# Weight slabs stored as four row groups: 8 KB reads in place of 32 KB reads in a hybrid attention and FFN layer

**Profiler page.** One profiled execution on the slowest core, in us unless ns is written; L12 is line 12 of the kernel. 1 busy time (PEld: TensorE's weight loads), 2 busy tenths in 40 slices (PEclk: granted clock), 3 DMA queues, 4 the chain that ended last, 5 costly groups with the idle time before them and its releaser, 6 DMA issues.

```text
span 1789.0 us, 21549 instructions; the slowest of 8 cores (1779.6 to 1789.0 us)
## 1 busy us (share of the span) xinstructions
PE 1619.8 (91%) x8194; PEld 772.1 (43%) x8194; DVE 482.5 (27%) x835; ACT 347.0 (19%) x692; POOL 258.9 (14%) x251
## 2 busy tenths in 40 slices
PE   0235879999999999998999999999999999999996
PEld 0223434445544454444444444444444444444442
DVE  0123232127525552225311122100221110220047
ACT  1033345025533231123200000011000000001124
POOL 1000000000000000233000044000252000450036
PEclk9999889999999999999999999999999999999998
DMA  9887965696569749552588435452345532355423
GB/s 180 152 188 133 206 147 95 106 150 114 97 114 159 129 81 231 118 94 48 112 148 136 77 71 109 81 95 40 67 83 94 95 64 55 71 95 94 73 82 153
DMA packets 19512, 198.29 MB, mean 111 GB/s; under 512 B 2908, under 2 KB 3412, under 8 KB 5588
## 3 DMA queue, kind: packets, MB, share of 16 engines
q0 software_dynamic: 12080, 159.59, 50.9%
q1 hardware_dynamic: 7332, 37.33, 6.0%
HBM read 348.10 MB, written 8.39 MB: 199 GB/s over the span
## 4 chain that ended last, share of the span: by engine, by line
PE 84%; DMA 10%; DVE 2%; ACT 1%; issue 1%; POOL 0%; SPq 0%; POOLq 0%; DVEq 0%; ACTq 0%
PE psf L378 59%; PE psf L640 14%; DMA xt<-xs 6%; DMA glagb<-gla_norm_g 3%; PE psf L630 3%; PE psf L610 2%; DMA slab<-w_in 2%; PE psf L385 1%; PE psf L453 1%; ACT junkbc L656 1%; PE psf L372 1%; PE psf L395 1%; DVE xn L895 1%; PE psf L411 0%; PE psf L404 0%
## 5 line engine op out<-in xcount | busy, mean ns | idle before, releaser
L378 PE MATMUL psf<-h2T,slab 128*128 128x512 bf16 x2688 | 582.0, 379 | 0.0
L378 PEld LDWEIGHTS psf<-h2T,slab 128*128 128x128 bf16 x2688 | 262.7, 98 | 319.3 <-issue 4.0
L640 PE MATMUL psf<-slab,hT 128*128 128x512 bf16 x1152 | 249.1, 379 | 0.0
L1260 POOL TENSOR_TENSOR xres<-xres,etmp 128x512 f32<-128x512 f32 x160 | 212.9, 1336 | 246.2 <-DVE etmp L1100 246.2
L378 PE MATMUL psf<-hxT,slab 128*128 128x512 bf16 x1024 | 225.1, 379 | 0.0
L881 ACT ACTIVATE sgate<-psf 128x512 bf16<-128x512 f32 x88 | 52.6, 598 | 779.6 <-PE psf L378 761.2
L1234 DVE TENSOR_TENSOR hT<-psf,sgate 128x512 bf16<-128x512 f32 x88 | 60.8, 691 | 481.3 <-PE psf L378 481.3
L1100 DVE TENSOR_TENSOR etmp<-psf,bc 128x512 f32<-128x512 f32 x160 | 110.0, 691 | 277.0 <-PE psf L640 174.0
L640 PEld LDWEIGHTS psf<-slab,hT 128*128 128x128 bf16 x1152 | 112.7, 98 | 135.9
L378 PEld LDWEIGHTS psf<-hxT,slab 128*128 128x128 bf16 x1024 | 99.4, 98 | 119.3 <-issue 4.3
L378 PE MATMUL psf<-slab,hxT 128*128 128x512 bf16 x512 | 115.1, 379 | 0.0
(11 more groups left out here) (182 smaller groups left out, 1007.2 us busy)
## 6 DMA issues: line engine op xcount, KB each, us to landing
slab<-w_mod POOLq DMA_DIRECT2D x24, 2048.0 KB, 16.9
slab<-w_ffn_gate POOLq DMA_DIRECT2D x11, 2048.0 KB, 15.0
slab<-w_ffn_up POOLq DMA_DIRECT2D x11, 2048.0 KB, 14.9
slab<-w_in POOLq DMA_DIRECT2D x9, 2048.0 KB, 26.9
slab<-w_ffn_down POOLq DMA_DIRECT2D x12, 1536.0 KB, 11.9
xt<-xs SPq DMA_DIRECT2D x16, 1024.0 KB, 21.9
slab<-w_conv POOLq DMA_DIRECT2D x8, 1536.0 KB, 20.5
xres<-xs SPq DMA_DIRECT2D x8, 1024.0 KB, 14.8
```

The source lines that it names most:

```text
L378: ins = pe.matmul(ps, lhsT=lhs(k), rhs=rhs(k), start=(k == 0), stop=(k == KC - 1))
L640: ins = pe.matmul(ps[:], lhsT=hT[:, c, t * 128:(t + 1) * 128], rhs=slab[:, c, :], start=(c == 0), stop=(c == nk - 1))
L1260: pool.tensor_tensor(out=x, in0=x, in1=etmp[added[0] % 2][:], op=ALU.add).then_inc(G.sem, G.tick("res", added[0]))
```

**Old kernel.**

| | before |
|---|---|
| time, median of 3 | 1818.0 us (1790.97 to 2073.76) |
| profiled execution, its own time | 1790.59 us |
| its span, slowest core | 1789.0 us (cores 1779.6 to 1789.0) |
| TensorE busy | 1619.8 us, 91% |
| VectorE, ScalarE, GpSimd busy | 482.5, 347.0, 258.9 us |
| slab queue (q0) | 12080 packets, 159.59 MB, 50.9% of 16 engines |
| SyncE's queue (q1) | 7332 packets, 37.33 MB, 6.0% |
| HBM read | 348.10 MB |

**Reference program.**

```python
mx = silu(c) @ w_mod + b_mod                 # six vectors of D; the same for c_ctx
sh1, sc1, gt1, sh2, sc2, gt2 = split(mx, 6)
hx = rms(x, norm1_g) * (1 + sc1) + sh1       # context tokens: same weights, c_ctx's vectors
q, k, v, g, lf, lb, cb, cc, cx = split_proj(hx @ w_in)    # 2048 -> 6176 columns
o = gla_bidir(q, k, v, log_sigmoid(lf @ w_gf + b_gf) / 16,
              log_sigmoid(lb @ w_gb + b_gb) / 16, s_f, s_b)   # two scans, chunked
mix = concat([rms(o) * gla_norm_g * silu(g), cb * conv3(cc * cx, conv_w)]) @ w_out
x = x + gt1 * mix
h2 = rms(x, norm2_g) * (1 + sc2) + sh2
x = x + gt2 * ((silu(h2 @ w_ffn_gate) * (h2 @ w_ffn_up)) @ w_ffn_down)
return rms(x, final_g)
```

**Modification.** Each slab is stored as four groups of its rows (`s`), one after another: the dimension `s` now lies outside the partition. A partition's 32 KB run becomes four runs of 8 KB, in a full slab 1 MB apart; the load picks them up through rearranged views of both sides. The same values land at the same places in SBUF, and the instructions, their waits and their order stay as they were.

```diff
-    dram = {"w_mod": din("w_mod", [24, 128, KC * 512])}
+    dram = {"w_mod": din("w_mod", [24, 4, 128, 4 * 512])}
...
-    dram["w_in"] = din("w_in", [6, 128, KC * 512])
-    wl_d = din("w_low", [128, KC * 32])
-    dram["w_conv"] = din("w_conv", [8, 128, KC * 384])
+    dram["w_in"] = din("w_in", [6, 4, 128, 4 * 512])
+    wl_d = din("w_low", [4, 128, 4 * 32])
+    dram["w_conv"] = din("w_conv", [8, 4, 128, 4 * 384])
...
-    dram["w_ffn_down"] = din("w_ffn_down", [12, 128, 12 * 512])
-    dram["w_last"] = din("w_last", [2, 128, 8 * 1024])
+    dram["w_ffn_down"] = din("w_ffn_down", [12, 4, 128, 3 * 512])
+    dram["w_last"] = din("w_last", [2, 4, 128, 2 * 1024])
...
-                    pool.dma_start(out=slabs[i % NSLAB][:, 0:nk * cols], in_=src).then_inc(slab_in[i % NSLAB], 16)
+                    pool.dma_start(out=slabs[i % NSLAB][:, 0:nk * cols].rearrange("p (s x) -> p s x", s=4), in_=src.rearrange("s p x -> p s x")).then_inc(slab_in[i % NSLAB], 16)
...
-            pool.dma_start(out=wl[:].rearrange("p k c -> p (k c)"), in_=wl_d).then_inc(wl_in, 16)
+            pool.dma_start(out=wl[:].rearrange("p (s k) c -> p s (k c)", s=4), in_=wl_d.rearrange("s p x -> p s x")).then_inc(wl_in, 16)
...
-    k, n = w.shape[0] // 128, w.shape[1] // cols
-    return np.ascontiguousarray(w.reshape(k, 128, n, cols).transpose(2, 1, 0, 3).reshape(n, 128, k * cols))
+    k, n = w.shape[0] // 512, w.shape[1] // cols
+    return np.ascontiguousarray(w.reshape(4, k, 128, n, cols).transpose(3, 0, 2, 1, 4).reshape(n, 4, 128, k * cols))
```

More of the change, by code:

```diff
@@ L205, in program @@
     glag_d = din("gla_norm_g", [256])
-    dram["w_out"] = din("w_out", [4, 128, KC * 512])
-    dram["w_ffn_gate"] = din("w_ffn_gate", [11, 128, KC * 512])
-    dram["w_ffn_up"] = din("w_ffn_up", [11, 128, KC * 512])
-    dram["w_ffn_down"] = din("w_ffn_down", [12, 128, 12 * 512])
-    dram["w_last"] = din("w_last", [2, 128, 8 * 1024])
+    dram["w_out"] = din("w_out", [4, 4, 128, 4 * 512])
+    dram["w_ffn_gate"] = din("w_ffn_gate", [11, 4, 128, 4 * 512])
+    dram["w_ffn_up"] = din("w_ffn_up", [11, 4, 128, 4 * 512])
+    dram["w_ffn_down"] = din("w_ffn_down", [12, 4, 128, 3 * 512])
+    dram["w_last"] = din("w_last", [2, 4, 128, 2 * 1024])
     fg_d = din("final_g", [D])
```

**Effect.** The edit saved 2.5% of the run time.

The changed kernel is 2.5% faster: the ratio to the kernel before is 0.9752, with a 95% interval of 0.9707 to 0.9798. The median of its four runs is 1761.74 us (1746.56 to 1775.54), against 1805.84 us for four runs of the kernel before. Those medians include executions in which the cores of a die ran slower; the ratios, and the times given for the experiments, leave them out. The two profiled executions took 1790.59 and 1746.56 us, their spans are 1789.0 and 1744.9 us, and that difference of 44.1 us is what the traces explain.

What follows compares the result with a forecast made beforehand. The prediction took idle DMA time in the first 150 us as the bound on the gain; with a few us from the halo jobs, 15 to 35 us, likeliest 24, off 1791 gave 1767 us, range 1740 to 1797.

Steps and rivals of the forecast that it cites:

- Where the change acts: First 250 us; from 300 us TensorE is busy 198.46 of 200 us and slab loads end no wait.
- The mechanism, two queues in turns, packet by packet: First 250 us: DMA engines alternate between slab and x queues, so each x packet waits for one slab packet.
- The price of a turn: Slab packet about 1.9 us, so eight delay an x tile 15 us; with 8 KB reads about 0.5 us each.
- A tile in 8 to 12 us, the tables 10 to 15 us sooner: First 250 us: x tile lands in some 8 to 12 us; wait for small tables shrinks by 10 to 15.
- Most of the shorter waits can't be kept, the idle DMA time is the bound: First 150 us: only idle DMA time can be won, estimated at twice the 12.6 us idle before 150 us.
- nothing to win from 150 to 200 us, because the DMA engines are at 99%: From 150 to 200 us the DMA engines are at 99%, so nothing is won there.
- a few us in the halo jobs: Halo jobs, where tile waits leave TensorE idle: a few us more come back.
- The way to the other side, dearer loads with more descriptors and slabs that come late: First 300 us: 512 descriptors per slab, not 128, make loads 10% or more dearer; about 1830 us; slower 0.08.
- its own sum: Idle DMA time over the first 150 us plus a few us in halo jobs: 15 to 35 us, likeliest 24.

**Why the prediction was right in its mechanism, and where its sum was short.**

The main cause: in the first 270 us each DMA engine takes turns between the queue of the weight slabs and the queue of x, one packet (the run of one partition) each, so a 32 KB slab read ahead of every 8 KB x read made the x tiles late and left TensorE waiting. With 8 KB slab reads a tile lands in 12.0 us in place of 21.9, and the kernel ends 44.1 us sooner.

- **Where the change acts.** The prediction placed it in the first 250 us, with nothing to win or lose behind them. Right within some 20 us, as the halo matmuls end at 268.6 us (313.4 before): the changed kernel is 44.1 us ahead at the first down projection (983.0 against 1027.1 us) and 44.1 us at the end.
- **The mechanism, two queues in turns, packet by packet.** Right, and shown four ways. With the old layout in memory and each slab fetched by four loads of 8 KB reads, the kernel took 0.9765 of the time before (interval 0.9745 to 0.9784), so the layout itself is not the cause. With 16 KB reads the gain was 21 us and a tile landed in 16.2 us. With 8 KB slab reads but x in 4 KB packets, the same ratio of 2 to 1, a tile landed in 16.1 us and the time was 0.9843. And with slabs in 32 KB reads and x in 4 KB reads, 185 slab packets and 186 x packets went through between 178 and 198 us, 3.03 MB against 0.76 (as written to SBUF). The Trainium skill, "DMA: Bandwidth & Descriptors", section "Queues, rings and completion order", has each engine go round between its queues and switch only at the end of a packet; the traces agree, with a tile's landing of 12.0, 16.2 and 21.9 us at slab reads of 8, 16 and 32 KB. The Trainium skill gives 9 to 17 descriptors there as typical for a packet; here a turn is one partition's run, as the equal counts show.
- **The price of a turn.** The prediction took 15.0 / 8 = 1.9 us for a packet of a slab from a whole load's landing. From 150 to 250 us the slab queue of the kernel before used 73.8% of the engines for 12.37 MB, which is 1.56 us per 16 KB written. The 1.9 us was too high: 8 turns make 12.5 of the 21.9 us of the landing and not 15, and no run splits the rest. The time does not hang on it, since its sum was taken from the idle DMA time.
- **A tile in 8 to 12 us, the tables 10 to 15 us sooner.** 12.0 us at the median, the upper edge; the last table's wait fell from 47.15 to 38.42 us, 8.7 us, a little less than forecast.
- **Most of the shorter waits can't be kept, the idle DMA time is the bound.** Right for the stage before the halo jobs (those project the tokens outside the core's own): about 25 us were estimated from the idle share, and the first halo matmul came 23.4 us sooner, with the engines' share up from 0.58 to 1.02 between 120 and 150 us.
- **The step that failed: nothing to win from 150 to 200 us, because the DMA engines are at 99%, and a few us in the halo jobs.** Those jobs gave 21.4 us: their matmuls took 111.4 us from first to last in place of 132.8. That a full DMA engine has no time to give is true of its bytes, not of the order of them. In the stretch of 150 to 250 us the kernel before waited 20.78 and 21.57 us for two tiles while the slab queue moved 12.37 MB; from 250 to 300 us, when TensorE had all it needed, the DMA share fell to 0.48. With only the first eight slabs in small reads, the halo jobs began at 156.1 us, as early as in the changed kernel, but still took 131.4 us, and the whole gain was 25.8 us: close to the 24 that were forecast for the whole change. The missing 20 us are the turns in the halo stage itself.
- **A part of that term is the clock.** From 200 to 250 us the kernel before was granted 0.80 to 0.86 of full speed on its eight cores, a mean over pieces at the two levels, 2.4 and 1.2 GHz, with TensorE busy for 32.8 to 36.5 of the 50 us; the changed kernel was granted 1.00 on all eight, 2.4 GHz, and was busy for 49.5 to 50.0. The halo matmuls took 88.4 us busy before and 85.4 after, and TensorE's busy time in all fell from 1619.8 to 1614.1 us on the profiled cores, so the clock is worth about 3 us in the halo jobs and about 6 us at most, and it came together with the tile waits. "TensorE: Matmul & The Clock Gate" of the Trainium skill, "Part 1: The HAM clock gate", ties the clock to how busy the array is kept; these rows agree, though between 60 and 150 us the cores of the changed kernel had 1.00 or 0.51 to 0.53 at much the same work.
- **The way to the other side, dearer loads with more descriptors and slabs that come late.** It is there, and smaller than the gain. At four parts the slab queue used 921 to 991 us of the engines on the eight cores, against 853 to 911 before, 9% more on average and near the 10% that was named; GpSimd's issue of a modulation slab grew from 542 to 789 ns, off the path, and an FFN slab landed in 15.4 us for 15.0. TensorE's waits for modulation slabs grew from 8.6 to 38.3 us, while those for tiles and modulation rows shrank by 51.1. At eight parts it eats the gain of the tiles: the waits for modulation slabs were 77.6 us, and the ratio to before was 0.9793, no better than with four.

The prediction gave a gain of over 2% a chance of 0.32 and a time within 2% one of 0.60; what came was the gain, of 2.5%. The gain of 44.1 us is beyond the 15 to 35 of its own sum, for the one term named above. That 1746.56 us still lies in the range of 1740 to 1797 is due to the 16 us by which the range went below the sum, and that the median of all runs, 1761.74 us, comes near the 1767 of the forecast is luck.

**What to carry to other kernels.**

When a smaller load that is waited for shares the DMA engines with large prefetches on another queue, compare the bytes of one read of each: here the landing of 1 MB tiles went 21.9, 16.2, 12.0, 10.9 us as the rival's read went 32, 16, 8, 4 KB. Splitting the prefetch into reads no longer than those of the urgent load gave 2.5%, and the split can be had by more loads or by the host's layout; splitting further, to half of that, gave nothing more and cost 8 to 13% in engine time. And in a stretch with full DMA engines, ask whether what they carry is needed now: order has value there even when bytes can't be saved.

**What the runs showed of the hardware that was not expected.**

- Splitting the x reads in two against 32 KB slab reads cost only about 8 us, and the two early tile waits stayed at 29.41 and 29.79 us (31.32 and 30.31 before): a wait by turns is capped by the packets that the other queue holds, and a stalled consumer stops refilling it. In each of these two waits the slab queue moved 15 packets per engine, of the 16 that two slabs hold; in a later wait of 48.43 us, shortly before and in which three slab loads were issued, it moved 26. The cap was not tested alone.
- The two queues moved the same number of packets while both had work: 181 and 183 in 20 us of the kernel before, at 2.70 and 1.37 MB.
- The two sides are interchangeable as far as the ratio goes: 16 KB slab reads against 8 KB x reads, and 8 KB against 4 KB, land a tile in 16.2 and 16.1 us.
- Reads of 4 KB (written as 2 KB of bf16) took 8 to 13% more engine time for the same bytes than reads of 8 KB (997 to 1050 us on the eight cores, against 921 to 991 and, with x in 4 KB reads, 890 to 950); those of 8 KB took 9% more, or 4% with x in 4 KB reads, than reads of 32 KB (853 to 911 us).
- Between 60 and 150 us the granted clock differed from core to core without a trace in the time. In the changed kernel three cores had 1.00 there, 2.4 GHz, and five 0.51 to 0.53, nearly all of it 1.2 GHz; the halo jobs of the three began at 153.0 to 157.2 us, those of the five at 152.6 to 156.2. TensorE was busy for less than half of that stretch and waited for loads.
